# A hybrid decoder step on one core: prompt attention's jobs moved into the loop over the key cache

## The chip, the cores and the metric

One core of a Trainium2 chip runs one program for the whole step. The metric is the device time of one execution in microseconds; the span is the time from the first to the last instruction in one profiled execution. Engines are named as in the profile: PE (TensorE), DVE (VectorE), ACT (ScalarE), POOL (GpSimd), SP (which issues transfers). "L808" is line 808 of the kernel before.

## What is computed

One layer over 512 prompt tokens and 8 decoded sequences of 8 new tokens each. The input projection's columns feed two groups of heads, whose outputs are joined, projected and normalised.

```
h = x @ w_in                                    # 1024 -> qa fa ia ga | qb kb vb gb | qi ki wi
# group A (4 heads, 128x128 state): gated linear recurrence, RMSNorm, SiLU(ga)
S_t = diag(f_t) S_{t-1} + k_t (x) v_t ;  o_t = S_t^T q_t
# group B (8 heads x 64): sparse attention
scores = sum_h wi_h * relu(qi_h . ki)           # the indexer, 16 heads
sel    = top_k(scores)                          # 128 keys for a prompt query, 256 for a decoded one
p      = softmax(q . k[sel] / 8) ; o_b = p @ v[sel] * SiLU(gb)
y      = LayerNorm(ALPHA * x + [o_a ; o_b] @ w_out)
```

Decoded queries attend to 2048 cached keys in pages of 128, found through a page table, and to the 8 new ones.

## The kernel before

Every engine has its own instruction list, written out by hand, and the lists meet in semaphores. All data is float32 but for one bf16 bias. The stages, in PE's order:

- Input: the tokens are turned, the indexer's keys are made, and the indexer runs for the decoded sequences.
- Late projections: `pe_project` makes tile after tile (128 tokens x 512 columns, 8 matmul calls, each two instructions in the trace) of groups 1 to 5 (indexer queries, v, k, q). `act_evac` takes each out of its bank. The tiles of groups 4 and 5 carry the prompt's indexer jobs along, five a tile. Meanwhile DVE finds the decoded queries' top 256 by 32 rounds of max and match-replace (L1220, L1222). ACT, DVE and POOL also have work for the prompt's indexer scores, which end in `SP[1..3]`, 128 queries x 256, 384 and 512 keys.
- The loop over the cached keys and values: 32 key groups n (8 sequences x 4 groups of four pages). SP loads four key pages and POOL four value pages per group, two buffers each. PE turns the keys (`turn_keys`, L647), forms logits (L661, L664), turns the probabilities of group n-1 (`turn_probs`, L684) and multiplies the values (`values`, L695). DVE takes keys, maxima and probabilities out of the banks, ACT the other half of the keys and the exponential. Into each iteration PE also gets half a token tile or one feature half of a filling projection (`unit`, L719 and L733: g_b, two feature groups for the recurrence, i_a), and DVE three steps (`strike`, L1312, L1314) of the prompt's own top 128: 96 steps for three blocks of queries, 16 rounds each.
- Behind the loop: four tiles of g_a (L733), and a second loop of 32 prompt attention jobs a (8 heads x 4 query blocks b). A job is `prompt_logits` (L821), `mask_and_max` (L1409, DVE), an exponential (L1092, ACT), `turn_prompt` (L830), a copy out (L1100, ACT), `prompt_values` (L839), and `attended` (L1416, L1421, DVE). The recurrence of group A goes between these jobs: 8 levels, each with `differences` on DVE and POOL (L1389, L1581), an exponential (L1114, ACT), two products (L1460 on DVE, L1591 on POOL), 4 or 5 `level_job`s on PE (L808) whose results DVE takes out under a mask (`scores_out`, L1401). One level goes with three attention jobs (`level_of`, `jobs_of`). Then come `decay_queries` (L1428), `to_chunk_end` (L1440) and last products (L1470, L1604).
- A second block: chunk states, outputs, norm, the output projection and the final LayerNorm.

The order inside a level is fixed by semaphores: `differences(l)` waits for both products of level l-1, the exponential for both differences, the products for the exponential, `level_job` for both products, and from its fourth job on for `scores_out` three jobs earlier (three banks). DVE's `differences(l+1)` stands ahead of `scores_out` of level l.

DVE's list into the loop: top 256, `bias_s` (L1225 to L1227), a few small operations, `qbd` (L1233, L1236), two turned query tiles (L869), four memsets (last L1249), then the loop's first `keys_out` (L1255), for which PE's second `turn_keys` call waits.

Of the kernel before, what the change touches and what calls it, by code (L numbers as in the profile page):

```python
# [6 lines left out]
ALU = mybir.AluOpType  # L7
# [8 lines left out]
P = 128  # L16
# [6 lines left out]
KC = D // P  # L23
# [88 lines left out]
def hybrid_step(nc, x_prompt, x_sample, cache_k, cache_v, cache_kidx, state_hgrn, page_table,  # L112
# [9 lines left out]
    with ExitStack() as ctx:  # L122
# [104 lines left out]
        tr2, tr2_act, tr2_dve = sem("tr2"), sem("tr2_act"), sem("tr2_dve")  # L227
# [30 lines left out]
        def tiles(g, first, last):  # L258
# [5 lines left out]
        ORDER = EARLY + LATER + tiles(3, 0, NT + 1) + tiles(4, 0, NT + 1) + [(5, NT)] + tiles(5, 0, NT)  # L264
        SLOT = {x: n for n, x in enumerate(ORDER)}
        FIRST_TILE = {g: [x for x in ORDER if x[0] == g][0] for g in range(1, GB_)}
        LAST_TILE = {g: [x for x in ORDER if x[0] == g][-1] for g in range(1, GB_)}
# [3 lines left out]
        TURNS = [("k", 0), ("k", 1), ("q", NT), ("k", 2), ("k", 3), ("k", NT)] + [("q", t) for t in range(NT)]  # L271
        TURN_NO = {x: n for n, x in enumerate(TURNS)}
        TURN_AT = {NT: TURNS[0:1], 0: TURNS[1:2], 1: TURNS[2:4], 2: TURNS[4:5], 3: TURNS[5:6]}
# [10 lines left out]
        probs = [carve(512) for _ in range(2)]  # L284
        pT = [carve(512) for _ in range(2)]
# [8 lines left out]
        v_buf = [carve(4 * W2).rearrange("p (g n) -> p g n", n=W2) for _ in range(2)]  # L294
        seq = [small[:, a:a + 32] for a in (0, 160)]
# [17 lines left out]
        FB, KB0, SB0, PTB, OB, MB = 0, 1, 3, 5, 6, 7  # L313
# [8 lines left out]
        BY_TOKEN = {g: [(g, t, h) for t in range(NT) for h in range(2)] + [(g, NT, 0)] for g in (GB_, IA_)}  # L322
        UNITS = (BY_TOKEN[GB_][2:] + [("f", i, h) for i in FEATURES[:4] for h in range(2)] + BY_TOKEN[IA_]
                 + [("f", i, h) for i in FEATURES[4:] for h in range(2)])
        assert len(UNITS) == NG
        FILLS = ([(GB_, t) for t in range(NT + 1)] + [("f", i, h) for i in FEATURES[:4] for h in range(2)]
                 + [(IA_, t) for t in range(NT + 1)] + [("f", i, h) for i in FEATURES[4:] for h in range(2)]
                 + [(GA_, t) for t in range(NT + 1)])
# [31 lines left out]
        lgt = [spare[:, 512 * a:512 * a + 512] for a in range(2)]  # L360
        prb = [spare[:, 1024 + 512 * a:1536 + 512 * a] for a in range(2)]
        prT = [spare[:, 2048 + 512 * a:2560 + 512 * a] for a in range(2)]
# [4 lines left out]
        gate_ok, gb_ok, f_ok, ln_ok = sem("gate_ok"), sem("gb_ok"), sem("f_ok"), sem("ln_ok")  # L367
# [8 lines left out]
        NLEV = len(LEVELS)  # L376

# [5 lines left out]

        LEAD, STEP = 2, 3
        LAST = LEAD + STEP * NLEV

        def level_of(a):

            l, c = (a - LEAD) // STEP, (a - LEAD) % STEP
            return (l, c) if 0 <= l < NLEV else (None, c)  # L390

        def jobs_of(a):

            l, c = level_of(a)
            if l is None or c == 2:
                return range(0)
            n0, n1 = FIRST[l], FIRST[l + 1]
            return range(n0, n0 + 3) if c == 0 else range(n0 + 3, n1)
# [9 lines left out]
        with nc.Block() as block:  # L408
# [45 lines left out]
            def late_tiles():  # L454
                return tiles(4, 0, NT + 1) + [(5, NT)] + tiles(5, 0, NT)
# [26 lines left out]
            def _(pe):  # L482
# [132 lines left out]
                def turn(x, bank):  # L615
# [4 lines left out]
                    pe.wait_ge(tr2_act, min(n, 6))  # L620
# [6 lines left out]
                def relevance_and_turns(g, t):  # L627
                    turns = TURN_AT[t] if g == 5 else []
                    for x in turns[0:1]:
                        turn(x, RB)  # L630
                    prompt_relevance(g, t)
                    for x in turns[1:2]:
                        turn(x, RB)
# [20 lines left out]
                def logits(n):  # L654
# [3 lines left out]
                    if n >= 2:  # L658
                        pe.wait_ge(ex, q_no(n - 2) + 1)
# [19 lines left out]
                def turn_probs(n):  # L679
                    pe.wait_ge(ex, q_no(n) + 1)  # L680
                    if n:
                        pe.wait_ge(p_ev, q_no(n - 1) + 1)
# [1356 lines left out]
```

## Time and profile before

| | us |
|---|---|
| median of 3 runs (lowest, highest) | 784.34 (782.57, 790.61) |
| the profiled execution, its own time | 787.79 |
| its span | 786.1 |
| PE busy | 734.3 (93%) |
| DVE busy | 491.0 (62%) |
| ACT busy | 265.0 (34%) |
| POOL busy | 238.1 (30%) |

The engines overlap, so the shares don't add up. The profiled execution lies 3.45 us above the median of the three runs, and its own time 1.7 us above its span. The mean granted TensorE clock was 0.968 of full speed.

### The profile page before, as it was taken

What the parts mean: (1) busy time and instruction counts of PE and PEld (TensorE: products, weight loads), DVE (VectorE), ACT (ScalarE), POOL (GpSimd) and SP (SyncE); (2) the same over time, 40 slices, a digit from 0 to 9 for tenths busy, and PEclk for the clock granted to TensorE, in tenths of its full rate; (3) what the DMA queues carried; (4) which work ended last, traced back from release to release, by engine and by line L of the source; (5) the groups of instructions that cost most, each with busy time, mean ns of one, the idle gap of its engine ahead of it and who ended that gap; (6) DMA issues with size and microseconds to landing.
All of it is one profiled execution on the core that took longest, in us unless ns stands there. A gap on an engine that the chain in (4) does not pass through costs nothing. (4 is left out here: it accounts for less than half of the span.)

```text
span 786.1 us, 13385 instructions
## 1 busy us (share of the span) xinstructions
PE 734.3 (93%) x4554; PEld 433.9 (55%) x4554; DVE 491.0 (62%) x923; ACT 265.0 (34%) x571; POOL 238.1 (30%) x342
## 2 busy tenths in 40 slices
PE   4688999999999899999999999999999997989994
PEld 3344444544444455767655566774477774864441
DVE  0213399999999546545555645555489985294535
ACT  3104710235665122223223222226556444340000
POOL 2610013046987223222222222221143461450000
PEclk9899999999999899999999999999999996699998
DMA  9900063060400588988888899861040000510611
GB/s 229 376 17 1 4 212 115 1 220 1 167 1 0 161 252 257 348 262 282 290 253 256 257 306 310 279 191 43 14 200 2 1 1 0 159 70 0 199 55 41
DMA packets 61316, 114.68 MB, mean 146 GB/s; under 512 B 8370, under 2 KB 21763, under 8 KB 61251
## 3 DMA queue, kind: packets, MB, share of 16 engines
q1 hardware_dynamic: 31122, 52.28, 21.7%
q0 software_dynamic: 12448, 40.27, 15.1%
q10 hardware_dynamic: 17680, 21.30, 8.1%
q8 instruction: 37, 0.61, 0.3%
q14 instruction: 29, 0.23, 0.1%
HBM read 106.60 MB, written 7.23 MB: 145 GB/s over the span
## 5 line engine op out<-in xcount | busy, mean ns | idle before, releaser
L473 PE MATMUL banks<-wbuf,xT 128*128 128x512 f32 (+1 forms) x448 | 147.4, 533 | 5.5 <-DMA wbuf<-in_w_in 5.5
L338 POOL DMA_DIRECT2D arena<-in_cache_v x128 | 70.0, 547 | 205.3 <-issue 205.3
L473 PEld LDWEIGHTS banks<-wbuf,xT 128*128 128x128 f32 (+1 forms) x448 | 65.8, 176 | 81.1 <-issue 70.8
L733 PE MATMUL banks<-wbuf,xT 128*128 128x512 f32 (+1 forms) x288 | 101.2, 531 | 0.0
L1262 DVE TENSOR_REDUCE small<-banks 128x1 f32<-128x512 f32 x32 | 22.1, 692 | 98.6 <-PE banks L664 98.6
L1220 DVE MAX8 small<-arena 64x8 f32<-64x2112 f32 x32 | 75.1, 2348 | 1.3
L1222 DVE MATCH_REPLACE8 arena<-small,arena 64x2112 f32<-64x2112 f32 x32 | 74.7, 2334 | 0.0
L647 PE MATMUL banks<-ident,arena 128*128 128x128 f32 x512 | 69.0, 278 | 4.1 <-DVE wbuf L1255 3.8
L647 PEld LDWEIGHTS banks<-ident,arena 128*128 128x128 f32 x512 | 57.1, 142 | 25.7 <-issue 19.3
L719 PE MATMUL banks<-xT,arena 128*128 128x288 f32 x256 | 67.4, 406 | 0.0
L1028 ACT COPY wbuf<-banks 128x512 f32<-128x512 f32 x64 | 37.2, 582 | 75.8 <-PE banks L647 69.8
L733 PEld LDWEIGHTS banks<-wbuf,xT 128*128 128x128 f32 (+1 forms) x288 | 41.0, 174 | 35.7 <-issue 32.8
L1035 ACT ACTIVATE arena<-banks,small 128x512 f32<-128x512 f32 x32 | 22.0, 688 | 96.5 <-DVE small L1262 96.5
L719 PEld LDWEIGHTS banks<-xT,arena 128*128 128x128 f32 x256 | 46.1, 190 | 10.1
L1503 POOL TENSOR_TENSOR arena<-arena,rope 128x64 f32<-128x64 f32 (+4 forms) x60 | 19.2, 350 | 93.8 <-ACT arena L890 92.4
L1537 POOL TENSOR_TENSOR late<-late,arena 128x256 f32<-128x256 f32 (+2 forms) x45 | 44.9, 999 | 6.0 <-ACT arena L964 0.8
L1255 DVE COPY wbuf<-banks 128x512 f32<-128x512 f32 x64 | 43.4, 679 | 0.8 <-PE banks L647 0.8
L808 PE MATMUL banks<-arena 128*128 128x128 f32 (+1 forms) x288 | 35.1, 275 | 6.1 <-DVE arena L1460 3.2
L808 PEld LDWEIGHTS banks<-arena 128*128 128x128 f32 (+1 forms) x288 | 31.9, 185 | 13.9 <-issue 9.7
L1275 DVE COPY arena<-banks 128x512 f32<-128x512 f32 x32 | 22.1, 689 | 27.3 <-PE banks L684 27.3
L695 PEld LDWEIGHTS banks<-arena 128*16 128x16 f32 x1024 | 25.1, 96 | 17.5 <-issue 17.5
L695 PE MATMUL banks<-arena 128*16 128x128 f32 x1024 | 34.1, 274 | 0.0
(256 smaller groups left out, 1139.7 us busy)
## 6 DMA issues: line engine op xcount, KB each, us to landing
arena<-in_cache_k SPq DMA_DIRECT2D x128, 256.0 KB, 3.4
arena<-in_cache_v POOLq DMA_DIRECT2D x128, 256.0 KB, 3.8
wbuf<-in_w_in ACTq DMA_DIRECT2D x8, 2048.0 KB, 12.8
arena<-in_w_in ACTq DMA_DIRECT2D x8, 512.0 KB, 6.0
arena<-in_x_prompt SPq DMA_DIRECT2D x8, 256.0 KB, 6.0
wbuf<-in_w_out SPq DMA_DIRECT2D x1, 2048.0 KB, 9.0
xT<-in_w_out SPq DMA_DIRECT2D x1, 2048.0 KB, 13.7
arena<-in_x_prompt SPq DMA_DIRECT2D x4, 512.0 KB, 8.4
```

The source lines that it names most:

```text
L338: e.dma_start(buf[n % 2][:, i, :], cache[bass.ds(pg, 1), 0].rearrange("a p h d -> p (a h d)")).then_inc(arrived[n % 2], 16)
L473: mm = pe.matmul(psum[a * NS:a * NS + ROWS[t], n % PB, 0:w // split], xT[:, c, t * P:t * P + ROWS[t]], wbuf[:, WB[g], c, a * w // split:(a ...
L647: mm = pe.transpose(psum[:, KB0 + j % 2, i * P:(i + 1) * P], k_buf[n % 2][:, i, j * P:(j + 1) * P], ident[:])
L695: mm = pe.matmul(psum[32 * j:32 * j + 16, OB, g * P:(g + 1) * P], pT[n % 2][:, i * P + 32 * j:i * P + 32 * j + 16], v_buf[n % 2][:, i, j * ...
L719: mm = pe.matmul(psum[:, FB, 0:HALF], w_f[m % 2][:, c, :], xT[:, c, half * HALF:(half + 1) * HALF], start=(c == 0), stop=(c == KC - 1), sk ...
L733: mm = pe.matmul(psum[a * NS:a * NS + ROWS[t], bank, 0:512 // split], xT[:, c, t * P:t * P + ROWS[t]], wbuf[:, WB[g], c, a * 512 // split: ...
L808: mm = pe.matmul(psum[0:w, n % 3, h * w:(h + 1) * w], kk[:, h, c0:c0 + w], qq[:, h, c0:c0 + w], start=True, stop=True, skip_group_check=True)
L1028: nc.scalar.copy(kg[n % 2][:, j, :], psum[:, KB0 + 1, :]).then_inc(kg_act, 1)
L1220: nc.vector.max(best[0:NS, 0, :], S).then_inc(topk, 1)
L1222: nc.vector.match_replace(S, best[0:NS, 0, :], S, TAKEN).then_inc(topk, 1)
L1255: nc.vector.tensor_copy(kg[n % 2][:, j, :], psum[:, KB0, :]).then_inc(kg_dve, 1)
L1537: nc.gpsimd.tensor_tensor(SP[b], SP[b], src, ALU.add).then_inc(pacc, 1)
```

## The change

- The 32 prompt attention jobs go into the loop over the key groups, job a in iteration n = a, now by block (b = a // 8) and not by head. `probs`, `pT`, `prb`, `prT`, `lgt` have one buffer each. Decode logits have one bank (`SB`), prompt logits and prompt outputs share one (`AB`), and both kinds of turned probabilities share `PTB`.
- The prompt's top 128 for blocks 1 and 2 (64 `strike` steps) and their biases stand in front of the loop in DVE's list; block 3 is struck in the first 16 iterations, two steps each.
- The five tiles of g_b become group 6 of the late projections, with SiLU in `act_evac`. Before, one stood in front of the loop and the others in it.
- The filling projections left (i_a, 8 feature groups) are dealt out by a table `PLAN` from costs per chunk; an iteration takes as many chunks as bring it to a common goal.
- The four turned query tiles in front of the loop are spread over the tiles of groups 5 and 6, all taken out by ACT.
- Behind the loop stands the recurrence alone, with the g_a tiles dealt between levels 0 to 2.

```diff
-        ORDER = ... + tiles(4, 0, NT + 1) + [(5, NT)] + tiles(5, 0, NT)
+        ORDER = ... + tiles(4, 0, NT + 1) + [(5, NT)] + tiles(5, 0, NT) + tiles(6, 0, NT + 1)
-        probs = [carve(512) for _ in range(2)]
-        pT = [carve(512) for _ in range(2)]
+        probs, pT, prb, prT = (carve(512) for _ in range(4))
-        FB, KB0, SB0, PTB, OB, MB = 0, 1, 3, 5, 6, 7
+        FB, KB0, SB, AB, PTB, OB, MB = 0, 1, 3, 4, 5, 6, 7
+        FILLS = ([("f", i, h) for i in FEATURES[:4] for h in range(2)] + [(IA_, t, 0) for t in range(NT + 1)]
                  + [("f", i, h) for i in FEATURES[4:] for h in range(2)])
+        COST = {x: 0.49 if x[0] == "f" else 0.43 if x[1] == NT else 0.86 for x in FILLS}
+        OWN = [4.7 + 0.55 * (n // HB + 1) + 0.5 * (n % 4 == 3) for n in range(NG)]
+        GOAL = (sum(OWN) + KC * sum(COST.values())) / NG
...
                 for n in range(NG + 1):            # PE
                     if not last:
                         turn_keys(n, 0)
-                        unit(n, 0)
+                        project_more(*PLAN[n][0])
+                        prompt_logits(n)           # waits lout >= n
...
                         turn_probs(n - 1)          # waits also ltr_ev >= n
...
                         turn_keys(n, 1)
-                        unit(n, 1)
+                        project_more(*PLAN[n][1])
+                        turn_prompt(n)             # waits lex >= n + 1 and p_ev of n - 1
...
                         values(n - 1)
+                        prompt_values(n)           # waits ltr_ev >= n + 1
                         logits(n)                  # waits ex of n - 1, before: of n - 2
...
-                token_tile(GA_, 1, everything, 1, 0)
-                token_tile(GA_, 2, everything, 2, 0)
-                token_tile(GA_, 3, everything, 0, FILL_NO[GA_, 0] + 1)
+                project_more((GA_, 1, 0), range(KC), 1)
+                project_more((GA_, 2, 0), range(KC), 2)
+                level(0)
+                project_more((GA_, 3, 0), range(4), 3)
+                level(1)
+                project_more((GA_, 3, 0), range(4, KC), 3)
+                level(2)
+                project_more((GA_, NT, 0), range(KC), 4)
+                for l in range(3, NLEV):
+                    level(l)
...
                 for n in range(NG + 1):            # ACT
                     if n:
                         exponential(n - 1)
                     if n < NG:
                         keys_out(n, 1)
+                        filled_by(*PLAN[n][0])
+                        prompt_exponential(n)      # waits lmax, ltr
                         keys_out(n, 3)
+                        filled_by(*PLAN[n][1])
+                        prompt_probs_out(n)        # waits ltr, lpv
...
+                dve.wait_ge(sp_ok, 3)              # DVE, in front of the loop
+                prompt_bias(0, 0)
+                for k in range(4 * ROUNDS):
+                    strike(1 + k % 2, k // 2, max(k - 1, 0))
+                for b in (1, 2):
+                    prompt_bias(b, 4 * ROUNDS)
...
                     if more:                       # DVE, in the loop
                         keys_out(n, 0)
-                        strike(3 * n)              # and 3n + 1, 3n + 2 further on
+                        strike(3, 2 * n, ...)      # and 2n + 1 further on, for n < 16
+                        mask_and_max(n)
                     probs_out(n - 1)
                     keys_out(n, 2)
+                    attended(n)
                     negmax(n)
...
+                differences(1)                     # DVE, behind the loop
+                for l in range(NLEV):
+                    for n in range(FIRST[l], FIRST[l + 1]):
+                        scores_out(n)
+                    if l + 1 < NLEV:
+                        ...                        # the product of level l + 1
+                    if l + 2 < NLEV:
+                        differences(l + 2)
+                decay_queries()
+                to_chunk_end()
```

## Rows read from the trace of the kernel before

**Rows 1.** Busy time by stage (--windows): the loop, and what follows to the second block
```profile
255.90:533.62 277.72, 273.66 (x2485) 176.08 (x2483) 151.20 (x365) 73.62 (x175) 70.00 (x128) 0.99 0.82 262
542.45:676.19 133.74, 122.10 (x676) 85.91 (x673) 101.25 (x212) 65.71 (x121) 44.59 (x23) 0.92 0.09 34
```

**Rows 2.** Timeline of DVE at the way into the loop: start, duration
```profile
254.13 1.22 DVE L1225 TENSOR_SCALAR bias_s<-arena 64x2048 bf16<-64x2048 f32 x1
...
261.75 0.69 DVE L1255 COPY wbuf<-banks 128x512 f32<-128x512 f32 x1
```

**Rows 3.** Timeline of PE at the way into the loop
```profile
247.18 7.13 PE L733 MATMUL banks<-wbuf,xT 128*128 128x512 f32 x16
...
262.49 1.97 PE L647 MATMUL banks<-ident,arena 128*128 128x128 f32 x8 [3.84 <-DVE wbuf L1255]
```

**Rows 4.** Timeline of DVE: steps of the prompt's top 128 in the loop
```profile
399.08 0.42 DVE L1312 MAX8 small<-late 128x8 f32<-128x256 f32 x1
...
401.82 0.55 DVE L1312 MAX8 small<-late 128x8 f32<-128x384 f32 x1
...
410.54 0.41 DVE L1314 MATCH_REPLACE8 late<-small,late 128x256 f32<-128x256 f32 x1
410.87 0.08 DVE L1314 MATCH_VALUE_LOAD late<-small,late 128x8 f32 x1
410.94 0.54 DVE L1314 MATCH_REPLACE8 late<-small,late 128x384 f32<-128x384 f32 x1
```

**Rows 5.** Timeline of PE: iteration 1 begins, and what follows iteration 31 begins
```profile
269.34 1.09 PE L647 MATMUL banks<-ident,arena 128*128 128x128 f32 x8
...
533.62 3.70 PE L733 MATMUL banks<-wbuf,xT 128*128 128x512 f32 x8
```

**Rows 6.** Timeline of PE: prompt attention steps with 128 and with 512 keys
```profile
575.98 0.48 PE L821 MATMUL banks<-late 64*128 64x128 f32 x2
576.40 0.66 PE L830 MATMUL banks<-ident,wbuf 128*128 128x128 f32 x4
...
582.02 1.06 PE L839 MATMUL banks<-v_tok,wbuf 128*128 128x128 f32 x8
...
586.13 1.12 PE L821 MATMUL banks<-late 64*128 64x512 f32 x2
```

**Rows 7.** Groups by shape (--lines), 600 to 651 us: count, busy, mean ns
```profile
L1401 DVE COPY_PREDICATED arena<-arena,banks 128x512 f32<-128x512 uint8 x20 | 13.7, 724 | 1.4 <-PE banks L808 1.2
L1389 DVE TENSOR_TENSOR arena<-arena 128x1024 f32<-128x1024 f32 x4 | 11.2, 2811 | 0.0
L1460 DVE TENSOR_TENSOR arena<-arena 128x1024 f32<-128x1024 f32 x4 | 7.8, 1943 | 0.0
...
L1114 ACT ACTIVATE arena<-arena 128x2048 f32<-128x2048 f32 x4 | 7.6, 1910 | 0.0
...
L1591 POOL TENSOR_TENSOR arena<-arena 128x1024 f32<-128x1024 f32 x4 | 9.4, 2352 | 18.2 <-ACT arena L1114 18.2
```

**Rows 8.** Timelines of DVE and POOL: the prompt's biases, the scans, the recurrence's last products
```profile
546.60 0.89 DVE L1348 TENSOR_SCALAR late<-late 128x256 f32<-128x256 f32 x3
...
552.50 5.10 DVE L1380 TENSOR_TENSOR_SCAN arena<-keep,arena 128x576 f32<-128x576 f32 x4
...
651.22 2.56 DVE L1428 TENSOR_TENSOR arena<-arena 128x2304 f32<-128x2304 f32 x1 [0.72 <-ACT arena L1120]
...
654.88 2.62 DVE L1440 TENSOR_TENSOR arena<-arena 128x2048 f32<-128x2048 f32 x2
...
659.73 3.18 POOL L1604 TENSOR_TENSOR arena<-arena 128x576 f32<-128x576 f32 x1 [12.79 <-ACT arena L1123]
```

**Rows 9.** Timeline of PE: three level jobs, and a wait late in the attention loop
```profile
621.76 2.92 PE L808 MATMUL banks<-arena 128*128 128x128 f32 x24 [0.74 <-issue]
...
654.50 0.76 PE L839 MATMUL banks<-v_tok,wbuf 128*128 128x128 f32 x2 [2.11 <-DVE late L1421]
```

**Rows 10.** Granted clock behind that wait (--windows; third column from the end)
```profile
664.00:668.00 4.00, 4.00 (x10) 1.82 (x8) 1.21 (x5) 0.96 (x3) 0.00 (x0) 0.50 0.00 0
```

More of the change, by code:

```diff
@@ L740, in unit @@
-                def unit(n, part):
-                    kind, i, h = UNITS[n]
-                    if kind == "f":
-                        feature_half(i, h, range(4 * part, 4 * part + 4))
-                    elif i == NT:
-                        token_tile(kind, i, range(4 * part, 4 * part + 4))
-                    else:
-                        token_tile(kind, i, range(4 * h + 2 * part, 4 * h + 2 * part + 2))
-                everything = range(KC)
-                pe.wait_ge(proj_ev, max(n for n in range(len(ORDER)) if n % PB == FB) + 1)
@@ L751, in _, with prompt_logits, turn_prompt @@
-                token_tile(GB_, 0, everything)
+                def prompt_logits(a):
+                    b, h = a // HB, a % HB
+                    if a:
+                        pe.wait_ge(lout, a)
+                    r = DH * (h % 2)
+                    pe.matmul(psum[:, AB, 0:(b + 1) * P], qT[r:r + DH, h // 2, b * P:(b + 1) * P],
+                              kT[r:r + DH, h // 2, 0:(b + 1) * P], start=True, stop=True).then_inc(lg, 1)
+                def turn_prompt(a):
+                    b = a // HB
+                    pe.wait_ge(lex, a + 1)
+                    if a:
+                        pe.wait_ge(p_ev, q_no(a - 1) + 1)
+                    for k in range(b + 1):
+                        mm = pe.transpose(psum[:, PTB, k * P:(k + 1) * P], prb[:, k * P:(k + 1) * P], ident[:])
+                    mm.then_inc(ltr, 1)
@@ L752, in _, with prompt_values @@
+                def prompt_values(a):
+                    b, h = a // HB, a % HB
+                    pe.wait_ge(ltr_ev, a + 1)
+                    for k in range(b + 1):
+                        mm = pe.matmul(psum[:, AB, 0:P], prT[:, k * P:(k + 1) * P],
+                                       v_tok[:, k, (h // 2) * P:(h // 2 + 1) * P], start=(k == 0), stop=(k == b))
+                    mm.then_inc(lpv, 1)
                 pe.wait_ge(prelu, 3 * HI)
-                for t in range(NT):
-                    turn(("q", t), SB0 + 1 + t)
+                pe.wait_ge(tr2_act, len(TURNS))
@@ L1095, in probs_out @@
[L1095 to L1105 removed]
+                filled((GA_, 1, 0), 1)
@@ new lines, in _ @@
+                filled((GA_, 2, 0), 2)
+                for l in range(1, NLEV):
+                    act.wait_ge(diff_ok, l)
+                    act.wait_ge(diff_k_ok, l)
+                    nc.scalar.activation(dec[:, :, 0:span(l)], dec[:, :, 0:span(l)], ACT.Exp).then_inc(dec_ok, 1)
+                    if l == 2:
+                        filled((GA_, 3, 0), 3)
+                    if l == 4:
+                        filled((GA_, NT, 0), 4)
+                        act.wait_ge(fill_ev, len(FILLS))
@@ L1395, in scores_out @@
                     if c < NT:
-                        out, mask, src = sc[:, c], levels[:, l], psum[:, n % 3, :]
+                        out, mask, src = sc[:, c], levels[:, l], psum[:, LB + n % 3, :]
                     else:
```

429 lines of the change are left out of this document (172 added, 257 removed).

## The prediction

> **What bounds the kernel now.** I read the page's engine shares first, then busy time by stage, then PE's timeline, then the others where PE waits. PE bounds the loop: 273.7 of 277.7 us busy, transfers at 0.82 of their engines, DVE at 54% [rows 1]. Its iterations start 8.53 us apart ((533.62 - 269.34) / 31, [rows 5]), and nearly all of PE's idle time there is one wait of 3.84 us at the start, for DVE's first copy of keys [rows 3]. DVE comes late because the search for the decoded top 256 ends at 254.13, and small work follows until 261.75 [rows 2]. Behind the loop, up to the second block, 133.7 us pass with PE 122.1 and DVE 101.3 busy [rows 1]: attention jobs fill PE's holes between the recurrence's levels.
>
> So PE's instructions are the same before and after. What the change alters is PE's idle time, its clock, and where DVE's 64 steps stand. I sum the three stages.
>
> **A: in front of the loop, +28 us.** DVE is the late engine there, and it gets 64 steps and two biases ahead of the loop. A step's length is its duration less an overlap of 0.08: the match over 256 keys lasts 0.41 and the next load starts 0.33 after it [rows 4]. With a value load of 0.07 a round of both blocks takes 0.34 (max, 256) + 0.40 (load and match, 256) + 0.47 (max, 384) + 0.53 (load and match, 384) = 1.74 us [rows 4]. 16 rounds are 27.8 us. The biases of blocks 0, 1 and 2 are five linked instructions like those of 0.89 us for three [rows 8], 1.8 us with their handovers. Two copies of turned queries leave (1.4 us). The first keys are copied at 261.75 + 27.8 + 1.8 - 1.4 = 290.0, 28.2 us later. The upper bound takes full durations and no overlap, 2.06 a round: +33.5 us. The lower bound is 28.
>
> PE has more to do in front of the loop too, but that is covered: a g_b tile takes 7.0 us [rows 3], so four and a half, with five turns of 0.45, reach from 247.18 to 281. Then come the first keys turned, a filling and the first logits, to 284. PE waits there some 6 us for DVE, where it waited 3.84 [rows 3]. Without this cover g_b would cost 25 us. Both waits are followed by some microseconds at the half clock, so that part cancels. POOL's indexer sums and the stores end before 261.75, or DVE could not have copied then; SP's and POOL's first page loads have 28 us more time.
>
> **B: the loop, +30 us.** As PE bounds it, it grows by PE's work. The g_b tiles leave: 3.5 x 7.0 = 24.5 us. 32 jobs come in. Logits take 0.42 us for 128 keys (575.98 to 576.40) and 1.12 less 0.07 overlap for 512, so 0.63 and 0.84 between [rows 6]. Turning costs 0.12 a block (0.49 for four, start to start), the values 0.245 a block (0.98 for four) [rows 6]. That is 2.94 + 10 x 0.12 + 10 x 0.245 = 6.6 us for the four block counts of one head, 53 us for eight heads. The diff's own table prices it at 0.55 a block, 44 us, which is my lower bound: the slope of the rows (0.21 + 0.12 + 0.22) without the fixed part that each logits instruction pair shows. I take 53, measured, and keep 44. 53 - 24.5 = +28.5.
>
> The new waits: before, `logits(n)` could run while the exponential of n - 1 was still out. Now `turn_probs(n-1)` stands behind `prompt_logits(n)`, which waits for `attended(n-1)`, and the turned probabilities of both kinds share a bank. The longest chain is the end of `logits`, DVE's maximum (0.7), ACT's exponential (0.9), the next turn: 1.7 us. PE covers it with a turn of keys (0.93), a filling (0.49 at least, by the table) and prompt logits (0.42): 1.84. The other chains (mask and exponential against turn, keys and filling; copy out against `values`) have 0.2 to 1 us to spare, except where an iteration has next to no filling. DVE's iteration stays near 6 of some 9.4 us. I put 1.5 us on all 32 together; the upper bound is 0.2 us each, 6.4. Behind a late PE wait here stands everything PE does. Transfers: 2 MB per iteration, which now lasts longer.
>
> **C: behind the loop, -39 us.** Count from 542.45. The scans end at 557.6, 15.1 us in; the prompt's biases, 1.8 us, leave DVE's list ahead of them [rows 8], so `differences(1)` starts at 13.4. A level's chain with 1024 columns is differences 2.81, exponential 1.91, POOL's product 2.35 [rows 7] and three handovers of 0.1: 7.4 us. With 1152 columns it is 8.3 in proportion (an estimate), but the fourth and fifth level jobs now wait for `scores_out`, which stands behind the differences; 3.2 + 0.7 + a job of 1.0 [rows 9] + one of 0.8 + mask 0.4 + DVE's product 2.2 give 8.9 with the handovers. Levels 1 to 3 take 26.7 (to 40.1), 4 takes 8.1, 5 to 7 take 22.2 (to 70.4). Then the last four level jobs and a mask (4.7), L1428 and two copies (2.9), L1440 (2.6), an exponential (2.2), L1604 (3.2) [rows 8] and the change of block (0.4): 86.5 us. Before: 133.7. At the full clock this is -47.2. PE's g_a tiles (24.5 us) are hidden up to level 3: level 0 is ready when two are done, and one half tile each stands between the levels. The transfers of w_out wait for the last tile, 40 us in, and have 46 left.
>
> But from level 4 on PE has four jobs (3.9 us) in 7.4 and idles 2.7 us at a stretch. The one time before that PE idled for 2.11 us late in the attention loop, the granted clock fell to 1.2 GHz, and it stayed there at 664 to 668 although PE was busy throughout [rows 9, 10]. At the half clock four jobs take 7.8 and lie on the chain: 7.8 + mask 0.9 + product 1.9 = 10.6, 3 us more a level; if it recovers during the jobs, some 1.8. Four levels: 7 us, bounds 0 and 12. POOL's five gate products beside DVE's last steps: an allowance of 1 us. C = -47.2 + 8 = -39.2.
>
> The Trainium skill ("TensorE: Matmul & The Clock Gate", "A second HAM failure mode: psum-queue depth-cycling") says that idle spells of PE between groups of matmuls make the clock swing between its levels, and this speaks against stage C; by it the sum is +19, without it +12.
>
> **Sum:** 28.2 + 30 - 39.2 = +19 us. The tail (109.9 us) starts after a slow clock in both. The profiled execution took 787.8, so 806.8; it lies 3.4 above the median of the runs, 784.3, so 803.
>
> **Rivals.**
> - The clock holds in the recurrence: for it, the mean clock of the stage before was 0.92 with 11.6 us of idle time in it [rows 1]. +12 (28.2 + 30 - 46.2): 796.
> - Attention costs in the loop what the table says, and the clock holds: 28.2 + 44 - 24.5 - 46.2 = +1.5: 786, no change.
> - The loop turns from PE's work to a chain of waits through the single buffers. It decides where filling is short. One microsecond an iteration is +32 on top: 835. Against it: the chains above.
> - Faster: PE's busy time in the loop hides waits that the profile doesn't show (its ends are modelled), and the jobs fill them. It decides once the loop grows by less than 11 us; with 5 us the sum is 28.2 + 5 - 47.2 = -14: 770. Against it: PE shows 1.5% idle time there [rows 1], nearly all of it the wait at the start.
>
> **How the numbers follow.** Forecast 803: 0.50. Clock holds: 0.20. No change: 0.14. Chain of waits: 0.07. Faster: 0.09. The bounds are A 28 to 33.5, B 19.5 to 35, C -47 to -35: from 784 to 818. The range is 785 to 819, which leaves out the faster rival, the chain and a little more. One per cent, 7.8 us, is about what a measurement of this kernel can tell from no change. Slower: 0.50 + 0.20 + 0.07, less a little as the two first reach down: 0.74. Same 0.17, faster 0.09.
>
> **What would show it.** DVE's first L1255 near 290, PE idle some 6 us before it. Iteration 32 of the loop starting near 592 (533.62 + 58), with PE over 98% busy. The second block 95 us behind the loop, DVE's differences 7.4 to 9 us apart at the full clock, 9 to 10.6 at half, and a granted clock of 0.5 in places from level 4 on. I am wrong if the loop grows by less than 20 us, if DVE's steps overlap more than 0.08, or if recurrence levels take under 7 us.

## The result, and the profile after

| | before | after |
|---|---|---|
| median of 4 runs each (lowest, highest), us | 786.30 (782.57, 790.61) | 821.04 (820.25, 822.27) |
| span of the profiled execution, us | 786.1 | 818.9 |

The ratio is 1.0424, 95% interval 1.0378 to 1.0471: slower by 4.2%. I had forecast 803, with 819 as the upper end of the range.

The profile's page of the kernel after: busy time, then the 40 slices (20.5 us each).

```profile
PE 741.6 (91%) x4554; PEld 438.6 (54%) x4554; DVE 485.4 (59%) x921; ACT 268.0 (33%) x573; POOL 250.1 (31%) x342
...
PE   4789999999999979999999999999998866389995
...
PEclk9899999999999989999999999999999966699998
```

PE has as many instructions as before. In slices 31 to 35 it idles part of the time, and in slices 33 to 35 its clock is at 0.6: that is the recurrence, now alone.

PE's timeline: the first and the second call of `turn_keys` (L645 now) in iteration 0, the start of iteration 1, what follows the start of iteration 31, and the g_a tiles (L730 now):

```profile
282.80 1.06 PE L645 MATMUL banks<-ident,arena 128*128 128x128 f32 x8 [0.97 <-ACT late L850]
...
290.62 1.97 PE L645 MATMUL banks<-ident,arena 128*128 128x128 f32 x8 [4.40 <-DVE wbuf L1220]
...
298.82 1.09 PE L645 MATMUL banks<-ident,arena 128*128 128x128 f32 x8
...
598.43 3.70 PE L730 MATMUL banks<-wbuf,xT 128*128 128x512 f32 x8
...
607.26 14.00 PE L730 MATMUL banks<-wbuf,xT 128*128 128x512 f32 x32
```

Beside the rows of before [rows 3, 5] this splits the 32.8 us of the spans:

| stage | before | after | change | forecast |
|---|---|---|---|---|
| A: up to the second `turn_keys` | 262.49 | 290.62 | +28.1 | +28.2 |
| B: from there to the four g_a tiles | 279.96 | 316.64 | +36.7 | +30 |
| C: from there to the second block | 133.74 | 102.49 | -31.2 | -39.2 |
| the second block to the end | 109.91 | 109.15 | -0.8 | 0 |

The windows of the loop (iterations 1 to 31) and of stage C; columns as in [rows 1]:

```profile
298.82:598.43 299.61, 299.43 (x2665) 195.68 (x2661) 143.94 (x380) 100.89 (x259) 65.58 (x120) 1.00 0.72 226
607.26:709.75 102.49, 67.84 (x373) 53.69 (x369) 67.53 (x77) 33.11 (x23) 56.66 (x23) 0.82 0.12 44
```

The loop is PE's work: 299.43 of 299.61 us. Stage C has 67.84 us of PE's work in 102.49, at a mean clock of 0.82. PE's timeline there, one row a level (0, 1, 3, 4, 5, 7; levels 2 and 6 began at 641.92 and 679.93), and then the second block (L1640):

```profile
621.10 4.34 PE L813 MATMUL banks<-arena 128*128 128x128 f32 x40
...
631.98 4.42 PE L813 MATMUL banks<-arena 128*128 128x128 f32 x40 [2.90 <-POOL arena L1551]
...
651.37 4.42 PE L813 MATMUL banks<-arena 128*128 128x128 f32 x40 [1.57 <-POOL arena L1551]
659.84 6.29 PE L813 MATMUL banks<-arena 128*128 128x128 f32 x32 [4.05 <-POOL arena L1551]
669.85 6.40 PE L813 MATMUL banks<-arena 128*128 128x128 f32 x32 [3.72 <-DVE arena L1425]
...
690.11 6.51 PE L813 MATMUL banks<-arena 128*128 128x128 f32 x32 [3.70 <-DVE arena L1425]
709.75 2.66 PE L1640 MATMUL banks<-ident,arena 128*128 128x128 f32 x11 [13.13 <-PEq L409]
```

The starts of two levels lie 8.5 to 10.9 us apart. From level 4 on, four jobs last 6.3 to 6.5 us, and PE waits 3.7 to 4.1 ahead of each level. The timeline of DVE, POOL and ACT between levels 1 and 2 shows the chain that releases PE:

```profile
631.86 1.36 DVE L1380 TENSOR_TENSOR arena<-arena 128x1152 f32<-128x1152 f32 x1 [3.00 <-POOL arena L1551]
631.91 3.28 POOL L1541 TENSOR_TENSOR arena<-arena 128x1152 f32<-128x1152 f32 x1
...
635.28 2.13 ACT L1081 ACTIVATE arena<-arena 128x2304 f32<-128x2304 f32 x1 [7.81 <-POOL arena L1541]
...
637.44 1.36 DVE L1425 TENSOR_TENSOR arena<-arena 128x1152 f32<-128x1152 f32 x1 [0.56 <-ACT arena L1081]
637.48 4.30 POOL L1551 TENSOR_TENSOR arena<-arena 128x1152 f32<-128x1152 f32 x1 [2.30 <-ACT arena L1081]
...
641.86 3.28 POOL L1541 TENSOR_TENSOR arena<-arena 128x1152 f32<-128x1152 f32 x1
```

POOL's difference, the exponential and POOL's product fill the 9.95 us from 631.91 to 641.86. DVE's halves of the same size are done after 1.36 us. In the kernel before it was DVE that came out long and POOL short. The timeline of its DVE and POOL shows the two differences of one level:

```profile
579.20 2.11 POOL L1581 TENSOR_TENSOR arena<-arena 128x1152 f32<-128x1152 f32 x1 [1.37 <-DVE arena L1460]
...
579.36 3.16 DVE L1389 TENSOR_TENSOR arena<-arena 128x1152 f32<-128x1152 f32 x1
```

POOL had started 0.16 us ahead there, since `attended` stood in DVE's list before the difference. With attention gone, nothing stands there, and DVE starts first.

Level 1 took longer than level 2 on its way: from its differences (620.65) to its jobs (631.98) 11.3 us passed. In ACT's timeline a table load stands between POOL's difference and the exponential:

```profile
624.05 1.28 ACT L1081 ACT_TABLE_LOAD   x1 [2.17 <-POOL arena L1541]
```

In the kernel before ACT had no such load right ahead of level 1's exponential; its last one (563.96) stood ahead of an exponential of attention.

In the narrow levels behind level 4 the chain is another. POOL's product waits for PE's jobs of the level before, whose operand it overwrites, and DVE's product, started behind POOL's, comes out long:

```profile
666.31 2.36 POOL L1551 TENSOR_TENSOR arena<-arena 128x1024 f32<-128x1024 f32 x1 [3.60 <-PE banks L813]
```

PE's jobs had begun at 659.84 and lasted 6.29 us, POOL's product 2.36 us, and DVE's ended at 669.74. So the slow jobs themselves lie on the chain there.

### The profile page after: what moved, and what is told of

It is laid out like the page before. It is cut to its first block and busy times, and to the rows that moved or that the text cites. A ratio compares the mean times of both kernels' runs of the same rounds, so it can differ in the third digit from the quotient of the medians.

```text
span 818.9 us, 13354 instructions
## 1 busy us (share of the span) xinstructions
PE 741.6 (91%) x4554; PEld 438.6 (54%) x4554; DVE 485.4 (59%) x921; ACT 268.0 (33%) x573; POOL 250.1 (31%) x342
## 5 line engine op out<-in xcount | busy, mean ns | idle before, releaser
L645 PE MATMUL banks<-ident,arena 128*128 128x128 f32 x512 | 69.0, 278 | 5.4 <-DVE wbuf L1220 4.4
L645 PEld LDWEIGHTS banks<-ident,arena 128*128 128x128 f32 x512 | 57.0, 142 | 26.5 <-issue 21.3
L722 PE MATMUL banks<-xT,arena 128*128 128x288 f32 x256 | 71.2, 415 | 0.0
L730 PE MATMUL banks<-wbuf,xT 128*128 128x512 f32 (+1 forms) x192 | 66.8, 525 | 0.0
L813 PE MATMUL banks<-arena 128*128 128x128 f32 (+1 forms) x288 | 43.3, 323 | 21.5 <-DVE arena L1425 11.1
L1304 DVE SCALAR_TENSOR_TENSOR late<-banks,small,late 128x64 f32<-128x64 f32 x32 | 9.1, 284 | 89.7 <-PE banks L758 89.7
L813 PEld LDWEIGHTS banks<-arena 128*128 128x128 f32 (+1 forms) x288 | 41.9, 236 | 25.1 <-issue 24.6
L730 PEld LDWEIGHTS banks<-wbuf,xT 128*128 128x128 f32 (+1 forms) x192 | 27.7, 172 | 22.0 <-issue 20.8
L1294 DVE CUSTOM_DVE_ANT_0 arena<-banks,late 128x128 f32<-128x128 f32 (+3 forms) x32 | 15.7, 490 | 34.7 <-PE banks L742 34.6
```

What stands on the lines that cost most here:

```text
L645: mm = pe.transpose(psum[:, KB0 + j % 2, i * P:(i + 1) * P], k_buf[n % 2][:, i, j * P:(j + 1) * P], ident[:])
L722: mm = pe.matmul(psum[:, FB, 0:HALF], w_f[m % 2][:, c, :], xT[:, c, h * HALF:(h + 1) * HALF], start=(c == 0), stop=(c == KC - 1), skip_gro ...
L730: mm = pe.matmul(psum[a * NS:a * NS + ROWS[i], bank, 0:512 // split], xT[:, c, i * P:i * P + ROWS[i]], wbuf[:, WB[kind], c, a * 512 // spl ...
L813: mm = pe.matmul(psum[0:w, LB + n % 3, h * w:(h + 1) * w], kk[:, h, c0:c0 + w], qq[:, h, c0:c0 + w], start=True, stop=True, skip_group_che ...
```

## The experiments

Every ratio below is to the kernel before. Variants of the kernel after are compared with its 821.0 us across several chips and sets of runs, in which the kernel before had medians of 786.3, 789.1, 788.9 and 788.9 us. A difference of 3 us between two variants is thus no larger than what the same kernel shows between two sets, and their intervals overlap; where one is used below (experiments 6, 8 and 12), the stages in the traces carry the reading.

One thing must be taken off the spans first. DVE's search for the decoded top 256 has 32 rounds in every profile, but it begins between 99.2 and 104.4 us, and all of stage A moves with it. It was 99.22 before and 99.60 after.

### 1. The strikes just ahead of the block that needs them

```diff
-                for k in range(4 * ROUNDS):
-                    strike(1 + k % 2, k // 2, max(k - 1, 0))
...
+                def strikes(n, parts):        # four per iteration, in three places
+                    if n < 3 * HB:
+                        for i in parts:
+                            k = 4 * n + i
+                            strike(1 + n // HB, k % (2 * ROUNDS), k)
...
+                        if n % HB == HB - 1 and n < 3 * HB:
+                            prompt_bias(n // HB + 1, 4 * (n + 1))
```

> The changed kernel, with the 96 steps of the prompt's top 128 dealt out at four an iteration just ahead of the block that needs them, so that none stands in front of the loop. My theory: in front of the loop only DVE's steps make PE wait (4.4 us, then 3 to 4 us of half clock), and behind them PE's own g_b tiles are next, so of the 28 us on DVE only some 8 come back: 821 becomes 813. Rival 1: the whole 28 us come back (793). Rival 2: DVE's steps in the loop now delay the copies that PE waits for, and the loop grows by as much or more: 821 or above.

Measured: 814.01 us (812.69 to 815.25), ratio 1.0331 (1.0283 to 1.0379), span 812.3. The same call of `turn_keys` in PE's timeline:

```profile
286.50 1.09 PE L645 MATMUL banks<-ident,arena 128*128 128x128 f32 x8
```

It comes 4.1 us sooner and waits for nothing. Iteration 1 then starts 5.4 us later (291.93) where it was 8.2: without the wait, the work behind it no longer ran at the half clock. Together that is the 7 us, and the loop with four steps an iteration is no longer than before. So DVE's strikes cost only what PE waited for them and the slow work behind. The other 24 us of stage A are PE's own g_b tiles. What they add in front, they take from the loop but for 1 us (see B below).

### 2. Idle transposes in the recurrence, first try

```diff
+                pe.wait_ge(fill_ev, len(FILLS))
                 for l in range(3, NLEV):
                     level(l)
+                    for k in range(24 if l + 1 < NLEV else 80):
+                        pe.transpose(psum[:, 0, 0:P], ident[:], ident[:])
```

> The changed kernel, with 24 idle transposes behind each of the recurrence's levels 3 to 6 and 80 behind level 7; they compute nothing that is read. Theory of the clock: levels 4 to 7 start at the half clock and cost 10 us an interval where 8.5 is the length of POOL's and DVE's chain at the full one; with PE kept busy they cost 8.5, and the second block begins at the full clock: 8 us less, 813. Rival: the intervals are DVE's and POOL's own and the clock follows from them without cost: 821, or some us more where the transposes stand in the way.

Measured: 825.14 us (824.64 to 825.77), ratio 1.0475 (1.0428 to 1.0522). That is 4.1 us more than after and met neither of my cases, but the edit brought a fault of its own. The added wait makes level 3 start late, in PE's timeline:

```profile
657.74 6.51 PE L813 MATMUL banks<-arena 128*128 128x128 f32 x40 [7.14 <-ACT arena L995]
```

The last filling's copy stands in ACT's list behind an exponential, and PE waited 7.14 us for it; level 3 began at 657.74 and not at 651.37. So this run says nothing on the price of the clock. Experiment 8 mends it.

### 3 and 4. Both kernels without prompt attention

In the kernel after, all seven steps of the 32 jobs are left out of PE's, ACT's and DVE's lists, with the waits that led to them:

```diff
-                        prompt_logits(n)
...
-                        turn_prompt(n)
...
-                        prompt_values(n)
...
-                        prompt_exponential(n)
...
-                        prompt_probs_out(n)
...
-                        mask_and_max(n)
...
-                        attended(n)
```

> The changed kernel with the 32 prompt attention jobs left out on PE, DVE and ACT (the prompt's part of group B is not computed). If the loop is bound by PE's work, it shrinks by the start distances of the attention instructions in its own trace, 1.04 us a job at 128 keys to 2.67 at 512, together 59 to 60 us: 761. If the jobs also brought waits through the single buffers, it shrinks by more, 70 us or above. If I priced them right at first, by 53: 768.

Measured: 765.56 us, span 763.9. The window from iteration 1 to iteration 32:

```profile
298.48:544.36 245.88, 241.72 (x2367) 159.52 (x2363) 118.19 (x256) 68.92 (x167) 65.56 (x120) 0.99 0.84 277
```

And PE's waits in it (us in total, times, longest):

```profile
PE banks L645 <- DMA arena<-in_cache_k: 3.6, 1, 3.6
```

The window is 53.7 us shorter (299.61 - 245.88), but PE's busy time falls by 57.7 (299.43 - 241.72): without attention PE waits once for a load of keys, 3.6 us. Over the whole of stage B PE's busy time falls by 59.2 us (315.97 to 256.82), and the span by 55.0 (818.9 to 763.9). That is near the 59 to 60 that I expected for PE's work, and less in the time, since PE then waits for transfers and longer for DVE in front of the loop (6.0 us and not 4.4).

The same steps left out of the kernel before:

> The kernel before with the same 32 jobs left out behind the loop (the prompt's part of group B is not computed); its recurrence keeps its order. If attention was nearly free there because PE, DVE and ACT had holes between the levels, the stage falls from 133.7 to about 102, as in the changed kernel, and the time from 786 to about 755. If the recurrence needs only the 86.5 us of my first sum when it is alone in the old order, it falls by 47, to 739.

Measured: 763.46 us, span 761.8. The g_a tiles begin at 542.81 and the second block at 653.00, so the stage takes 110.2 us and not 133.7, which is more than both of my cases (102 and 86.5):

```profile
568.14 4.45 PE L808 MATMUL banks<-arena 128*128 128x128 f32 x40 [0.86 <-ACT arena L1011]
576.04 6.05 PE L808 MATMUL banks<-arena 128*128 128x128 f32 x40 [3.46 <-DVE arena L1454]
...
653.00 2.24 PE L1672 MATMUL banks<-ident,arena 128*128 128x128 f32 x9 [13.13 <-PEq L408]
```

The same 32 jobs cost 23.5 us behind the loop, where the recurrence leaves PE idle, and 55 of the time and 59 of PE's work in the loop, where PE has no idle time to give. By the spans attention costs 24.3 us before (786.1 - 761.8) and 55.0 after: a difference of 30.7, of the 32.8 by which the change is slower. Without attention the two kernels are 2.1 us apart. These are single runs, whose searches began up to 1.5 us apart. As soon as attention is gone, levels 1 to 4 are 10 to 11 us apart here too (576.04, 586.93, 597.68, 607.65).

### 5. DVE does both halves of the recurrence's differences and products

```diff
-                    _, right, edge = halves(cum, l)
+                    left, right, edge = halves(cum, l)
...
+                    nc.vector.tensor_tensor(halves(dec, l)[0], edge.to_broadcast(list(left.shape)), left,
+                                            ALU.subtract).then_inc(diff_k_ok, 1)
...
+                        nc.vector.tensor_tensor(halves(kE, l + 1)[0], halves(ky, l + 1)[0], halves(dec, l + 1)[0],
+                                                ALU.mult).then_inc(ke_ok, 1)
```

> The kernel after, with one edit: in the recurrence's levels DVE takes both halves of the differences and of the products (two instructions in a row each), and POOL takes none. In the kernel after POOL's difference (3.28 us), the exponential (2.12) and POOL's product (4.28) make up the whole 9.95 us of a wide level, while DVE's halves take 1.36 each. If DVE and POOL delay each other and POOL's halves are the chain: a wide level becomes 2 x 1.36 + 2.12 + 2 x 1.36 and handovers, 7.8 to 8 us, 2 less in each of three, and a narrow one some 0.5 to 1 less: 811 to 813. If POOL was never the limit (the level jobs, the masks and the clock set the levels): DVE has 2.7 us more in each level on the chain, and the time is 821 or up to 840.

Measured: 809.94 us (808.49 to 810.96), ratio 1.0274 (1.0231 to 1.0316), 11.1 us less than after, and span 807.4. DVE's timeline of one wide level:

```profile
629.36 1.36 DVE L1380 TENSOR_TENSOR arena<-arena 128x1152 f32<-128x1152 f32 x1
630.63 1.35 DVE L1382 TENSOR_TENSOR arena<-arena 128x1152 f32<-128x1152 f32 x1
...
634.83 1.34 DVE L1427 TENSOR_TENSOR arena<-arena 128x1152 f32<-128x1152 f32 x1
636.10 1.35 DVE L1430 TENSOR_TENSOR arena<-arena 128x1152 f32<-128x1152 f32 x1
637.48 1.36 DVE L1380 TENSOR_TENSOR arena<-arena 128x1152 f32<-128x1152 f32 x1
```

8.12 us a level against 9.95, and all of stage C 90.0 us against 102.5. One engine does both halves in 2.6 us; two engines together took 3.28 for a difference and 4.30 for a product. POOL's halves were the chain.

### 6. DVE loaded with idle copies in the loop

```diff
                         attended(n)
+                        for _ in range(6):
+                            me.link(nc.vector.tensor_copy(idle[:], ident[:]))
                         negmax(n)
```

> The kernel after, with six idle linked copies of 128 columns on DVE in each iteration of the decode loop, between the attended values and the maximum of the decode logits, over 1 us an iteration in all. If the loop is bound by PE's work and the chains through DVE have slack (my theory of the loop; PE shows 299.4 of 299.6 us busy): 821 to 826. If a chain of waits through DVE sets the loop and PE's busy time hides it (a rival of the prediction): over 1 us for each of 32 iterations, 850 or more.

Measured: 822.33 us (821.41 to 824.59), ratio 1.0425 (1.0385 to 1.0466). Groups of DVE in the loop:

```profile
L1343 DVE COPY idle<-ident 128x128 f32<-128x128 f32 x186 | 42.9, 231 | 5.3
```

DVE got 42.9 us more to do and the median rose by 1.3. (The span is 822.9, 4.0 more, but the search began 3.3 us later there, at 102.88.) The six copies of one iteration take 1.62 us on DVE, and stage B lasts 316.5 us with them and 316.6 without. So the chains through DVE have about that much slack an iteration, and the rival with a chain of waits falls.

### 7. The kernel before, with its idle spells filled

```diff
+                        if n == 0:
+                            for k in range(32):
+                                pe.transpose(psum[:, SB0, 0:P], ident[:], ident[:])
                         turn_keys(n, 1)
...
+                    if a > LAST:
+                        pe.wait_ge(lv_ev, len(JOBS))
+                        for k in range(18 if a == LAST + 1 else 8):
+                            pe.transpose(psum[:, 0, 0:P], ident[:], ident[:])
```

> The kernel before, with idle transposes on PE where it waits: 32 in the 3.84 us wait at the loop's start, and 18, then 8 at a time, in the waits of the last attention jobs behind the levels. If the half clock after an idle spell costs time in the kernel before: the stage behind the loop gets shorter by 2 to 6 us, and the start of the loop by up to 2: 779 to 783. If it costs nothing there, or the transposes delay what is behind them: 785 to 790.

Measured: 784.04 us (780.89 to 789.34, 10 runs) against 788.92 (784.42 to 791.76, 13 runs), ratio 0.9944 (0.9916 to 0.9972): 0.6% less than the kernel before, between my two cases (up to 783, from 785 on). Behind the loop the granted clock was 0.50 from 664 to 668 [rows 10]. Now the window around it reads, with the columns as above:

```profile
660.00:670.00 10.00, 8.87 (x62) 7.08 (x63) 4.91 (x16) 4.15 (x13) 3.06 (x1) 1.00 0.00 2
```

The stage behind the loop takes 130.6 us (542.57 to 673.15) and not 133.7. The other half of the edit gave nothing. At the loop's start PE was 2.28 us ahead (267.06 against 269.34), and PE's waits in the loop show where it stayed:

```profile
PE banks L647 <- DMA arena<-in_cache_k: 2.6, 1, 2.6
```

The same wait was 0.2 us in the kernel before. As in experiment 3, as soon as PE gets ahead, it waits for the key loads.

### 8. Idle transposes in the kernel after, mended

The wait for the last filling's copy now stands behind level 3's jobs, and the transposes begin behind level 4.

```diff
                 for l in range(3, NLEV):
                     level(l)
+                    if l == 3:
+                        pe.wait_ge(fill_ev, len(FILLS))
+                    for k in range(0 if l == 3 else 24 if l + 1 < NLEV else 80):
+                        pe.transpose(psum[:, 0, 0:P], ident[:], ident[:])
```

> The kernel after, with the idle transposes of the first such experiment, but only behind level 4 and on, so that the wait for the last filling's copy stands behind level 3's jobs and not ahead of them. If the half clock in the recurrence costs time: level 4's jobs start where they did (659.8), the three levels behind them take 9 us rather than 10, and the last jobs 3.9 rather than 6.4: 814 to 818. If the clock costs nothing, because POOL's and DVE's chain sets the levels: 820 to 823.

Measured: 817.80 us (817.13 to 820.83), ratio 1.0382 (1.0336 to 1.0427), 3.2 less than after. PE's timeline from level 4:

```profile
661.29 6.02 PE L813 MATMUL banks<-arena 128*128 128x128 f32 x32 [4.05 <-POOL arena L1555]
...
671.09 3.81 PE L813 MATMUL banks<-arena 128*128 128x128 f32 x32 [1.16 <-DVE arena L1429]
...
679.66 5.40 PE L813 MATMUL banks<-arena 128*128 128x128 f32 x32 [2.14 <-POOL arena L1555]
...
688.79 3.81 PE L813 MATMUL banks<-arena 128*128 128x128 f32 x32 [1.11 <-DVE arena L1429]
```

Level 4 to 7 takes 27.5 us and not 30.3, and from level 7 to the second block (706.95) it is 18.2 and not 19.6. So the half clock cost at least 4.3 us in stage C; the jobs of levels 4 and 6 still came out long. Where a level's jobs took 3.81 us, the next level came 8.57 us later (671.09 to 679.66), where it had been 10.1.

### 9. The three edits together

> The kernel after with three edits that each shortened it alone, together: the strikes dealt into the loop (7.0 less alone), both halves on DVE (11.1 less), the idle transposes from level 4 on (3.2 less). If the three act on different stages and waits: 821.0 - 21.3 = 799.7, between 797 and 803, still slower than the kernel before by over 1%. If the transposes no longer find the waits that they filled, since DVE's chain is shorter: 803 to 806.

Measured: 798.59 us (797.92 to 800.93), ratio 1.0122 (1.0086 to 1.0157). The sum holds to 1.1 us, so the three gains add up. With all three repaired the moved attention is still 1.2% slower than the kernel before, and 1.9% slower than the kernel before with its own idle transposes (784.04).

### 10 and 11. The kernel before, with both halves on DVE, and with the transposes too

> The kernel before, with the same edit as in the kernel after: both halves of the recurrence's differences and products on DVE, none on POOL. Behind the loop PE is busy there for 122.1 of 133.7 us with attention between the levels, so a shorter chain of levels has little to give: if PE's work bounds the stage, 784 to 789 against some 788. If the chain of levels sets it there too, 8 us less or more: 780 or below. If DVE, which has the masks of attention in the same list, becomes late: 792 or above.

Measured: 793.99 us (791.94 to 797.76, 9 runs), ratio 1.0069 (1.0046 to 1.0092). What gave 11 us in the kernel after costs 5 in the kernel before. PE's waits ahead of a level's jobs were 0.4 to 1.7 us in the kernel before and are 0.8 to 2.1 now. Two of them in PE's timeline:

```profile
589.99 4.54 PE L808 MATMUL banks<-arena 128*128 128x128 f32 x24 [2.08 <-DVE arena L1465]
...
603.24 2.92 PE L808 MATMUL banks<-arena 128*128 128x128 f32 x24 [1.65 <-DVE arena L1465]
```

The stage behind the loop grows from 133.7 to 140.2 us (541.42 to 681.58), and all of these waits are now for DVE's products. DVE has attention's maxima and outputs in the same list and no room for POOL's halves. Of my three cases this was the last.

> The kernel before with both edits: both halves on DVE, and the idle transposes in PE's waits at the loop's start and behind the last level (4.9 us less alone in its pairs with the kernel before). If the two are independent, 4 to 5 us less than the run with the halves alone.

Measured: 788.49 us (782.49 to 793.48, 10 runs), ratio 0.9986 (0.9949 to 1.0022), 5.5 less than with the halves alone; I had expected 4 to 5.

### 12. The order of two steps in the loop

```diff
-                        prompt_values(n)
                         if n == 0:
...
                             logits_new(n // 4)
+                        prompt_values(n)
```

On DVE `attended(n)` goes behind `negmax(n)` and `negmax_new(s)` in the same way.

> The kernel after, with the places of two steps exchanged in each iteration of the decode loop: PE does the values of the prompt job behind the decode logits and not ahead of them, and DVE the decode maximum ahead of the attended values and not behind them. The work is the same. If PE's work bounds the loop, as its 57.7 us of busy time for 31 jobs says: 819 to 823. If hand-overs between PE, DVE and ACT that the waits don't show stretch it: 815 or less, or 827 or more.

Measured: 818.13 us (817.08 to 821.45), ratio 1.0355 (1.0321 to 1.0389). The median is 2.9 less than after, outside both of the cases I had named. PE's timeline tells more than the times, since the search began late in the profiled execution (104.41, span 819.8), and level 1's jobs took 6.05 us there and not 4.42, which made stage C 1.6 us longer. One iteration of the kernel after:

```profile
305.71 1.07 PE L692 MATMUL banks<-arena 128*16 128x128 f32 x32
306.71 0.49 PE L758 MATMUL banks<-v_tok,arena 128*128 128x128 f32 x2
307.13 0.39 PE L659 MATMUL banks<-bias_s,pick 64*128 64x512 bf16 x1
...
308.44 1.09 PE L645 MATMUL banks<-ident,arena 128*128 128x128 f32 x8
309.37 2.11 PE L722 MATMUL banks<-xT,arena 128*128 128x288 f32 x8
```

And with the order exchanged:

```profile
309.64 1.07 PE L692 MATMUL banks<-arena 128*16 128x128 f32 x32
...
311.95 0.49 PE L758 MATMUL banks<-v_tok,arena 128*128 128x128 f32 x2
312.27 1.04 PE L645 MATMUL banks<-ident,arena 128*128 128x128 f32 x8
313.15 2.11 PE L722 MATMUL banks<-xT,arena 128*128 128x288 f32 x8
```

The same five steps take 3.51 us (309.64 to 313.15) and not 3.66. Two spans between starts are shorter: the values (L758) to the next step 0.32 and not 0.42, the turn of keys (L645) 0.88 and not 0.93. In neither kernel does PE idle here. Over the loop it adds up: from the first `turn_keys` of iteration 1 to the g_a tiles 303.7 us (302.80 to 606.50) and not 308.4 (298.82 to 607.26). So the time that a step takes on PE depends on what stands beside it, by some 0.05 to 0.1 us. Whether that is the neighbour's kind or the wait that stands in front of it, this run doesn't separate.

## Why the forecast came out 18 us low

The terms account for 13.8 us of the 18: B +6.7, C +8.0, A -0.1, the end -0.8. The rest is the step from the profiled execution to the median. I took off 3.4 us because the profiled execution of before lay that far above a median of three; over the last set of 18 executions the median of before is 788.85, and the profiled one (787.8) lay below it. The kernel after was profiled at 820.6, its median is 821.0.

Two steps failed. The larger is the length of a level of the recurrence at the full clock: 8.9 us wide and 7.4 narrow in the sum, 9.5 to 9.9 and 8.5 measured, and 11.3 for the first. The other is the price of an attention job in the loop: turning and values were put in proportion to the key blocks, and each job came out 0.2 us dearer.

**The direction and the mechanism were right.** PE bounds the loop, PE's work is the same, and attention moved from a stage with holes to one without. Experiments 3 and 4 price it directly: 55 to 59 us there, 23.5 here.

**A: right.** +28.2 forecast, +28.1 measured. Rounds of strikes are 1.72 us apart (1.74 forecast), and PE waits 0.97 + 4.40 us there where I had put 6. Experiment 1 shows the cover that I named: with the strikes gone from the front only 4.1 us of stage A come back.

**B: the mechanism was right, the term for attention mis-sized.** PE's busy time closes the account of stage B. With attention left out it is 256.82 us (experiment 3), before it was 279.74: all else that moved, the g_b tiles above all, took 22.9 us off where I had 24.5. Attention adds 59.2 where I had 53. PE's idle time grows by 0.5 (0.2 before, 0.7 after) where I allowed 1.5. Together +36.7, as measured: 6.2 and 1.6 us above the forecast, 1.0 below it.

The 6.2 us are in the sentence with 0.12 a block for turning and 0.245 for the values. Both are a quarter of the step over four blocks, so they have no fixed part. In the loop one block takes 0.20 us to turn (305.51 to 305.71) and 0.42 for the values (306.71 to 307.13), four blocks 0.53 and 1.09; the logits came as forecast. By such distances a head takes 7.4 us and not 6.6. A small part could have been read before: the values over one block took 0.31 us in the old stage (585.82 to 586.13). The rest, from 0.31 to 0.42, came with the new place. Experiment 12 shows such an effect: behind the logits the same step takes 0.32. It doesn't show that this is all of the rest.

**C: the levels were mis-sized; this is the larger miss, 8.0 us.** `differences(1)` started 13.4 us into the stage, as forecast. Against my marks of 40.1 us for level 3's start and 48.2 for level 4's, measured from the g_a tiles, they came at 44.1 and 52.6. Of the 4.0 us up to level 3, 2.4 fell in level 1, and 1.3 of these are ACT's table load, for which the sum had no term. The others come from the sentence that put a wide level at 8.9 us, with 3.2 for the differences and 2.2 for the product: I scaled DVE's durations and POOL's product of 2.35 us from a stage in which POOL started first. Alone in the list DVE starts first and POOL's halves take 3.28 and 4.30. Experiment 5 shows it from the other side.

From level 4's start to the second block (659.84 to 709.75) 49.9 us passed, where I had 38.3 and the allowances of 7 for the clock and 1 for POOL. A narrow level at the full clock costs 8.57 us by experiment 8, so three of them cost 25.7, 3.5 more than the 22.2 in the sum. They took 30.3, and the last jobs 6.51 us where they take 3.81: an estimate from these rows puts the clock at 4.6 + 2.7 = 7.3 us. What is left, 0.8 us, lies behind the last jobs. So the clock's allowance of 7 was right, though at the half clock the jobs took 6.3 to 6.5 us and not 7.8; what was wrong is the level at the full clock. Together: 4.4 us up to level 4, 3.5 for the levels behind it, 0.3 for the clock and 0.8 at the end, less the 1 us for POOL, are 8.0.

**The clock.** The prediction cited the Trainium skill ("TensorE: Matmul & The Clock Gate", "A second HAM failure mode: psum-queue depth-cycling") for idle spells that make the clock swing. The trace agrees: PE waited 4.05 us ahead of level 4, whose four jobs then took 6.29 us, and with transposes in the waits level 5's took 3.81 and not 6.40. The rival in which the clock holds by itself falls.

**The other rivals.** No change: its 44 us for attention was 15 too low. Chain of waits: experiment 6. Faster: it needed PE's busy time to hide waits; PE's busy time fell by the full 57.7 us in experiment 3.

**The range.** Its top, 818, came from the three upper bounds, 33.5 + 35 - 35 = +33.5. B passed its bound by 1.7 us and C by 3.8, A stayed 5.4 below its own, so that +32.8 still lay inside. That was luck: two of the three bounds were too narrow, and the slack of the third covered most of it. What carried the time out of the range in the end is the base that was put 3.4 too low.

## What to carry to other kernels

Work moved onto the bounding engine's full stage costs its whole length; where it came from, it may have cost less than half, as here, because it filled holes. Measure that with two kernels that leave the work out. When what filled the holes goes, the durations of the stage left behind are no longer those of its old rows: here engines started in another order, a table load came onto the chain, and the clock fell in the holes. A cheaper repair is to fill the holes: in the kernel before, idle transposes alone gave 0.6%.

## What I had not expected of the hardware

- When DVE and POOL each ran an instruction with two inputs in SBUF, the one that started first kept its speed, and the other came out longer by about what the first still needed. DVE first by 0.05 us: DVE 1.36 us, POOL 3.28, of which 1.97 lie behind DVE's end. POOL first by 0.16 us: POOL 2.11, DVE 3.16, of which 1.21 lie behind POOL's end. The product on POOL took 4.30 us beside DVE's 1.36. So two engines gained nothing over one after the other, and DVE alone did both halves in 2.6. The Trainium skill ("GPSIMD Engine Reference", "1. Specifications") says that POOL shares its SBUF interfaces with DVE and contends with DVE instructions that have two SBUF inputs; the trace agrees, and these are the prices.
- The same float32 matmuls take a different time in another order of steps: 0.32 or 0.42 us from the start of a values step over one block to the next step, with PE never idle.
- The 32 rounds of the search for the top 256 last the same in every profile, but begin between 99.2 and 104.4 us: 5 us of spread that arise ahead of everything changed here.
